# Three counts on VectorE and one on ScalarE, in place of two and two, in a bit-by-bit top-256 selection

**Profiler page.** The page is one execution under the profiler, slowest core; times in us unless marked ns, Lnnn a source line. Parts: engine busy times, 40 slices in busy tenths (PEclk is TensorE's granted clock), DMA queues, the critical chain, the costliest instruction groups (busy, mean ns, idle before and its releaser), DMA issues. The chain is left out here.

```text
span 3915.3 us, 54753 instructions
## 1 busy us (share of the span) xinstructions
PE 3703.0 (95%) x21676; PEld 2945.7 (75%) x21676; DVE 2063.6 (53%) x4711; ACT 1262.2 (32%) x2918; POOL 761.9 (19%) x812
## 2 busy tenths in 40 slices
PE   7998799999999999999989999999999999999998
PEld 5765577678777777778767777787777787788887
DVE  1673565386635554429746555067644654554442
ACT  1124333245243432221234333145343433312221
POOL 2200211111010133202000013323001011353334
PEclk9998899999999999999999999999999999999999
DMA  4332223332121223233231222335112022342223
GB/s 143 98 109 65 68 91 91 96 103 92 45 84 35 80 86 98 85 111 117 72 100 47 82 68 85 109 112 163 48 51 90 29 84 64 91 146 86 65 83 96
DMA packets 151608, 339.55 MB, mean 87 GB/s; under 512 B 30312, under 2 KB 68648, under 8 KB 138040
## 3 DMA queue, kind: packets, MB, share of 16 engines
q1 hardware_dynamic: 91576, 291.02, 23.8%
q10 hardware_dynamic: 59776, 45.02, 3.8%
HBM read 299.31 MB, written 36.68 MB: 86 GB/s over the span
## 5 line engine op out<-in xcount | busy, mean ns | idle before, releaser
L921 PE MATMUL PS<-xn,wring 128*128 128x272 f32 (+1 forms) x7168 | 1697.6, 397 | 26.7 <-DVE xn L1554 12.8
L921 PEld LDWEIGHTS PS<-xn,wring 128*128 128x128 f32 x7168 | 1382.8, 195 | 292.8 <-issue 35.8
L1966 POOL TENSOR_TENSOR xT<-xT,res 128x272 f32<-128x272 f32 (+1 forms) x320 | 256.1, 802 | 2269.5 <-ACT res L1204 2229.2
L921 PE MATMUL PS<-dense,wring 128*128 128x256 f32 (+1 forms) x2816 | 657.5, 391 | 11.4 <-ACT res L1204 6.1
L921 PEld LDWEIGHTS PS<-dense,wring 128*128 128x128 f32 x2816 | 533.6, 192 | 109.0 <-issue 11.7
L1204 ACT ACTIVATE res<-PS 128x272 f32<-128x272 f32 (+1 forms) x320 | 123.8, 389 | 541.6 <-PE PS L921 508.2
L942 PE MATMUL PS<-wring,xn 128*128 128x256 f32 (+1 forms) x1152 | 266.1, 391 | 5.3 <-ACT dense L1218 5.3
L942 PEld LDWEIGHTS PS<-wring,xn 128*128 128x128 f32 (+1 forms) x1152 | 213.8, 188 | 52.9 <-ACT dense L1218 6.5
L921 PE MATMUL PS<-catT,wring 128*128 128x272 f32 (+1 forms) x1024 | 233.8, 389 | 4.7 <-issue 2.8
L1212 ACT ACTIVATE dense<-PS 128x256 f32<-128x256 f32 (+1 forms) x176 | 68.3, 390 | 516.4 <-PE PS L921 472.7
L921 PEld LDWEIGHTS PS<-catT,wring 128*128 128x128 f32 x1024 | 194.2, 191 | 44.2 <-issue 11.3
(11 more groups left out here) (243 smaller groups left out, 4498.9 us busy)
## 6 DMA issues: line engine op xcount, KB each, us to landing
wring<-in_wu SPq DMA_DIRECT2D x88, 1024.0 KB, 4.9
wring<-in_wf SPq DMA_DIRECT2D x88, 512.0 KB, 3.8
wring<-in_wo SPq DMA_DIRECT2D x64, 512.0 KB, 3.7
wring<-in_wd SPq DMA_DIRECT2D x96, 320.0 KB, 2.9
wring<-in_wd SPq DMA_DIRECT2D x64, 384.0 KB, 3.1
wring<-in_wn SPq DMA_DIRECT2D x16, 1024.0 KB, 5.4
kv<-out_projT ACTq DMA_DIRECT2D x48, 256.0 KB, 4.3
out_projT<-dense SPq DMA_DIRECT2D x40, 272.0 KB
```

The costliest lines, as they stand in the source:

```text
L921: mm = nc.tensor.matmul(PS[:, dbank(t.g0), 0:cw], wtile(t.q, i), rhs, start=(kk == a), stop=(kk == b - 1))
L1966: nc.gpsimd.tensor_tensor(x, x, res[:, i % NRES, 0:cw], ALU.add).then_inc(s_res, 1)
```

**Timings so far.**

| | before |
|---|---|
| time, median of 3 runs (range) | 3904.29 us (3900.44 to 3910.33) |
| profiled execution: its time, its span | 3917.21 us, 3915.3 us |
| TensorE matmul busy | 3703.0 us (95%) |
| VectorE busy | 2063.6 us (53%) |
| ScalarE busy | 1262.2 us (32%) |
| GpSimd busy | 761.9 us (19%) |
| mean granted clock of TensorE | 0.968 |
| `Sign` counts on ScalarE (L1341), both stretches | x124, 134.3 us, mean 1086 ns |

**Reference program.**

```python
dots = jnp.einsum('bqhd,bsd->bqhs', qi, ki_all) * (D_I ** -0.5)
score = jnp.einsum('bqh,bqhs->bqs', wi, jax.nn.relu(dots))
score = jnp.where(mask, score, NEG_BIG)
_, sel = lax.top_k(score, n_sel)                 # n_sel = 256
k_sel, v_sel = gather(k_all, sel), gather(v_all, sel)
...
h = (jax.nn.silu(conv(h @ w_up_a)) * (h @ w_up_g)) @ w_down
```

**Patch.** One constant changes. With it the unit of 896 keys is counted by VectorE, and its candidate is moved with the near ones; the unit of 1024 keys alone stays with ScalarE.

```diff
 BITS = len(EXPONENTS) + MANTISSA
 LEAST = 2.0 ** -126
-ON_DVE = 2
+ON_DVE = 3
```

**Forecast.** The prediction took TensorE to bound the kernel. Half of VectorE's 8 us lag in the first stretch plus 1 us for the second made 5 us lost, 3909 us, with a range of 3897 to 3924 us.

**Effect.** About level: a run takes 0.35% more time than it did.

| | before | after |
|---|---|---|
| time, median of 7 runs each (range) | 3904.29 us (3900.44 to 3910.41) | 3919.57 us (3911.01 to 3930.92) |
| ratio, 95% interval | | 1.0035 [1.0019, 1.0050] |
| profiled execution: its time, its span | 3917.21 us, 3915.3 us | 3919.71 us, 3917.8 us |
| VectorE busy | 2063.6 us | 2133.4 us |
| ScalarE busy | 1262.2 us | 1197.8 us |

The kernel became slower by 15.3 us, with an interval of 7 to 20 us.

The account below looks back on a forecast made before the run.

Parts of the forecast that it names:

- VectorE's overload in the first selection: First bit-by-bit stretch, 815 to 980 us: VectorE falls 8 us behind, half absorbed by the matmul banks, 4 us lost.
- three outcomes: Whole kernel: faster by over 0.3%, chance 0.08; within 0.3%, chance 0.62; slower by over 0.3%, chance 0.30.
- TensorE sets the time, and the change acts through stalls that are passed on to the dense matmuls.: Both stretches: TensorE busy 162.6 of 165 and 154.1 of 157 us; only stalls passed on by VectorE or ScalarE matter.
- Each bit adds 1.24 us to VectorE and takes 1.03 + 0.19 us from ScalarE.: Each bit's 896-key count: 1.16 us plus 0.08 us reading on VectorE, 38 us per stretch of 31 bits.
- VectorE's waits for ScalarE's counts nearly vanish.: Both stretches: VectorE's 66 us of waiting for ScalarE's counts should nearly vanish.
- The late candidates hold ScalarE, and with it the evictions.: Both stretches: ScalarE awaits VectorE's candidates ahead of dense evictions, so the lag reaches TensorE once matmul banks are full.
- VectorE falls 8 us behind from 815 to 900 us (93 busy us in 85).: First stretch, some 16 bits: VectorE's 73 busy us grow to 93 in 85, 8 us behind, caught up by 980 us.
- Half of it is absorbed by the matmul banks.: First stretch: the matmul banks absorb half of VectorE's 8 us lag before it reaches TensorE.
- The second selection has room throughout, 1 us.: Second stretch, 2578 to 2735 us: VectorE's busy time grows from 109.5 to 148 of 157 us, costing 1 us.
- Strongest way to the other side: ScalarE, relieved of a quarter of its work, evicts sooner.: Both stretches: VectorE's lag stays in buffers, ScalarE's earlier evictions remove most of TensorE's 5 us idle, 3900 us.

**Why the time came out 15 us higher, and not 5.**

The main cause: the third count takes 1.19 us more of VectorE's time in each bit, and VectorE, which then waits for nothing through most of the first selection and at the end of the second, is late with results that TensorE, which sets the time, waits for. With that count cut to 64 of its 896 keys and all else as changed, the kernel took 3907.9 us beside 3906.3 before, which the runs can't tell apart; with the old split and one more such count on VectorE it took 3924.3 us. Load on VectorE alone makes the loss, and without most of it no loss is measured.

Timed between the same matmuls in one profiled execution of each kernel, the loss has three parts: 4.6 us at the start of the first selection, around a scaling of the norm that VectorE does and TensorE awaits there; 8.5 us in the 22 bits (500 matmuls) behind it, where VectorE is full; 5.3 us in the second selection, of which 2.9 are the wait for another such scaling. The forecast had 4 us for VectorE's overload in the first selection, 1 us for the second, and nothing for the norm's scaling. Its range, 3897 to 3924 us, holds the 3919.6 measured, but by its width: each of the three parts came out larger than its term. Of its three outcomes the likeliest was a time within 0.3% of before; the measured ratio is 1.0035, with an interval of 1.0019 to 1.0050 that leaves open on which side of 0.3% the change lies.

- *TensorE sets the time, and the change acts through stalls that are passed on to the dense matmuls.* Right. In the first selection TensorE's waits for VectorE's scaling of the norm and for ScalarE's evictions went from 0.7 us to 10.8 us (4.8 + 3.1 + 1.7 + 1.2).
- *Each bit adds 1.24 us to VectorE and takes 1.03 + 0.19 us from ScalarE.* The durations are right: 1.15 and 0.08 us were measured on VectorE. But the accumulator's reading starts before the count's record ends, so they don't add: a bit takes 1.19 us more of VectorE's time, 1.15 of it busy, and 1.04 us less of ScalarE's. VectorE was busy for 69.8 us more in all, against 76 forecast.
- *VectorE's waits for ScalarE's counts nearly vanish.* Right, from 65.9 to 14.3 us, and worth nothing: the waits moved to ScalarE, which now waits 78.9 us for candidates, 63 us more than before.
- *The late candidates hold ScalarE, and with it the evictions.* Seen in the trace (5.16 us idle ahead of two evictions, 3.07 us of TensorE's time), but not needed for most of the loss: with ScalarE waiting for no candidate the kernel still took 3917.5 us. It then waited 27.9 us for VectorE's convolution instead.
- *VectorE falls 8 us behind from 815 to 900 us (93 busy us in 85).* This is the mis-sized term. The sum took VectorE as full at 100% busy; in this work it is full at 93 to 94%, where its waits over 140 us sum to 0.2 us. The same sum with 1.15 busy us for each of the 16 bits and that share gives (73 + 18.4)/0.94 = 97 us of work for 85, 12 us behind.
- *Half of it is absorbed by the matmul banks.* Near in size, and where it was absorbed is shown only in part. Over the 500 matmuls behind the start, VectorE's 95.0 busy us of before and 22 bits at 1.15 make 120.3, which at 94% is 128 us of work for 114.6, some 13 too many; 8.5 us were lost, so about 5 never reached TensorE. With the count cut to 448 keys (0.68 us) the same sum gives 110 busy us and 117 us of work, and TensorE lost nothing there. Part of the work was done while TensorE waited for the norm, and part was put off: at the end of that stretch VectorE was 2.1 us later than before against the same matmuls, and two bits later it had caught up. What the banks held was not measured.
- *The second selection has room throughout, 1 us.* Wrong: it lost 5.3 us. By the forecast's own rows VectorE had 67.8 busy us of the last 95, and some 19 bits at 1.15 us make 89.7, 94%, which is full: the mean over the whole selection hid its end. There the norm's scaling, for which TensorE was already waiting 5.1 us, stands behind the last bits, and that wait became 8.0 us. Most of the rest are waits for GpSimd's sum of squares (1.6 us, new) and for ScalarE's evictions (3.9 us in place of 2.8); what makes these late was not followed further.
- *The start of the first selection* was not priced by itself: it lost 4.6 us. The norm's scaling stands between the second and third bit, and TensorE waited 4.8 us for it. Of the 4.6 us, 4.0 are TensorE's idle time, which went from 2.4 to 6.5 us. The rest is its clock: the granted clock over this part was 0.91, against 0.95 for the same matmuls before, a mix of its two levels of 2.4 and 1.2 GHz.
- *Strongest way to the other side: ScalarE, relieved of a quarter of its work, evicts sooner.* It was relieved of more (in the first selection's rows of the forecast it had 92.4 busy us, and 31 counts of 1.04 us are a third of that), and it did not matter: with 0.32 us more per bit on VectorE in place of 1.19, and ScalarE as relieved, the time was 3907.9 us against 3906.3, not 4 us less.

The Trainium skill, in "Perfetto Trace Analysis", section "Identifying the Most-Contended Engine", takes the share of busy time of VectorE as a fair measure of how close it is to its roofline. The trace agrees for a stretch, with VectorE full at 93 to 94% here and not at 100%. Over the whole span that share was 53%, and 54% after, and told nothing.

**What to carry to other kernels.**

Price a move between engines stretch by stretch, and find out first at what busy share the receiving engine is full: look for a stretch where it waits for next to nothing and read its share there, which was 93% (23.27 of 25 us, with 0.3 us of waits) in the trace before and 94% after. In the 500 matmuls where VectorE had waited 13 us before, the load that filled those waits was free, a few us beyond them could be put off at no cost, and what went further reached TensorE. Look apart from this for single steps on the path, such as a norm's scaling, that stand in the receiving engine's order behind the work that grows: each bit ahead of them makes them late, whatever the engine's mean share. And price an instruction by the time from its start to the start of the next, not by adding durations that overlap.

**What the runs showed of the hardware.**

- An accumulating compare on VectorE over 128 partitions took 0.28, 0.68, 0.87, 1.01 and 1.15 us for 64, 448, 640, 768 and 896 keys, near 0.21 us and 1.04 ns per key. The reading of the accumulator took 0.08 us and started some 0.07 us before the count's record ended, so that the next instruction started 1.19 us after a count over 896 keys (842.53 to 843.72). ScalarE's accumulating `Sign` took 1.03 us for 896 and 1.14 us for 1024 keys, and 0.19 us for the reading, but the next count started 1.04 us after one over 896 keys (816.03 to 817.07): the move took 64.4 busy us from ScalarE and gave VectorE 69.8.
- A run of VectorE instructions of 0.06 to 1.2 us, with no wait over 0.3 us, shows as 93 to 94% busy: 7.5 to 7.7 us of idle time over 337 to 347 instructions in four kernels, about 0.02 us for each.
